# Decoder layer on eight cores: LayerNorms 1 and 2 turned to features by a transposing DMA instead of TensorE

**Profile.** The page is one execution under the profiler, slowest core; times in us unless marked ns, Lnnn a source line. Parts: engine busy times, 40 slices in busy tenths (PEclk is TensorE's granted clock), DMA queues, the critical chain, the costliest instruction groups (busy, mean ns, idle before and its releaser), DMA issues.

```text
span 2465.5 us, 33372 instructions; the slowest of 8 cores (2449.8 to 2465.5 us)
## 1 busy us (share of the span) xinstructions
PE 2363.3 (96%) x13297; PEld 1219.3 (49%) x13297; DVE 735.3 (30%) x1287; ACT 423.3 (17%) x962; POOL 142.1 (6%) x267
## 2 busy tenths in 40 slices
PE   6999999999999999989888688999999999999997
PEld 3664566546654665456555234444444444444443
DVE  0112211221112111687576356522211211121128
ACT  0000000000000000355555216100000000000024
POOL 2100000000000000000000000000000000000000
PEclk9999999999999999999999799999999999999999
DMA  9983444434434445136444363574444344434422
GB/s 143 200 166 58 82 69 66 67 67 73 69 52 71 75 69 84 33 120 88 87 91 85 68 142 65 87 116 72 88 69 83 67 82 78 76 71 84 84 75 120
DMA packets 54439, 212.13 MB, mean 86 GB/s; under 512 B 5648, under 2 KB 13200, under 8 KB 46224
## 3 DMA queue, kind: packets, MB, share of 16 engines
q0 software_dynamic: 42480, 165.21, 41.1%
q1 hardware_dynamic: 11808, 44.80, 5.8%
HBM read 360.43 MB, written 14.75 MB: 152 GB/s over the span
## 4 chain that ended last, share of the span: by engine, by line
PE 87%; DMA 5%; DVE 3%; issue 2%; ACT 2%; SPq 0%; POOL 0%; DVEq 0%; ACTq 0%; POOLq 0%
PE ps L203 57%; PE ps L256 25%; PE ps L447 2%; DMA hall_d<-area 2%; DMA r<-hall_d 2%; PE ps L384 2%; DMA xb<-xin 1%; ACT xb L526 1%; ACT area L516 0%; DVE xb L705 0%; SPq L1076 0%; DVE r L736 0%; DVE r L969 0%; DVE r L966 0%; PE ps L315 0%
## 5 line engine op out<-in xcount | busy, mean ns | idle before, releaser
L203 PE MATMUL ps<-xb,wring 128*128 128x384 bf16 (+3 forms) x8240 | 1486.1, 343 | 2.0 <-DMA wring<-wst 2.0
L203 PEld LDWEIGHTS ps<-xb,wring 128*128 128x128 bf16 x8240 | 805.4, 98 | 669.1 <-issue 10.3
L256 PE MATMUL ps<-area 128*128 128x512 bf16 x2904 | 630.2, 379 | 0.0
L744 DVE TENSOR_TENSOR area<-area,ps 128x384 bf16<-128x384 f32 (+1 forms) x220 | 133.7, 608 | 1152.2 <-PE ps L203 1152.2
L256 PEld LDWEIGHTS ps<-area 128*128 128x128 bf16 x2904 | 284.0, 98 | 340.7
L537 ACT ACTIVATE area<-ps 128x384 f32<-128x384 f32 (+1 forms) x220 | 117.4, 534 | 1654.6 <-PE ps L203 1639.7
L736 DVE SCALAR_TENSOR_TENSOR r<-ps,r 128x512 f32<-128x512 f32 x272 | 187.0, 690 | 370.9 <-PE ps L256 362.8
L997 POOL DMA_DIRECT2D wring<-wst x218 | 115.6, 532 | 1667.4 <-PE ps L203 1445.0
L447 PE MATMUL ps<-wring,area 128*128 128x512 bf16 x512 | 115.7, 387 | 12.4 <-DVE r L978 7.0
L447 PEld LDWEIGHTS ps<-wring,area 128*128 128x128 bf16 x512 | 50.3, 99 | 76.7 <-issue 21.1
L384 PE MATMUL ps<-r,area 128*32 128x512 bf16 x448 | 39.5, 515 | 29.5 <-DMA r<-hall_d 29.5
(11 more groups left out here) (103 smaller groups left out, 596.9 us busy)
## 6 DMA issues: line engine op xcount, KB each, us to landing
wring<-wst POOLq DMA_DIRECT2D x218, 512.0 KB, 6.2
area<-wdn POOLq DMA_DIRECT2D x31, 1408.0 KB, 11.8
r<-xrow SPq DMA_DIRECT2D x9, 1024.0 KB, 38.8
r<-hall_d SPq DMA_DIRECT2D x28, 263.0 KB, 5.2
y<-r SPq DMA_DIRECT2D x7, 1024.0 KB, 3.9
area<-vec SPq DMA_DIRECT2D x5, 1024.0 KB, 9.8
xb<-xin POOLq DMA_DIRECT2D x12, 384.0 KB, 25.2
parked<-r SPq DMA_DIRECT2D x4, 1024.0 KB, 4.3
```

Source lines behind the costliest of these rows:

```text
L203: mm = e.matmul(out, m.wring[:, w % NW, k, :], src(k), start=(k == 0), stop=(k == KC - 1))
L256: mm = e.matmul(m.ps[bank][:, :], m.hT[:, c, i * 128:(i + 1) * 128], m.dslot[slot][:, c, :], start=(c == 0), stop=(c == FB - 1))
L744: e.tensor_tensor(m.hT[:, c, t0:t0 + n], m.sil[:, i % 2, 0:n], m.ps[2 * (i % 2) + 1][:, 0:n], ALU.mult).then_inc(m.sem("dve_h%d" % f), 1)
```

**Old kernel.**

| | before |
|---|---|
| time, median of 3 runs | 2461.52 us (2460.93 to 2462.22) |
| profiled execution | 2466.52 us, span 2465.5 us on its slowest core |
| PE busy | 2363.3 us, 96% of the span |
| DVE busy | 735.3 us, 30% |
| ACT busy | 423.3 us, 17% |
| DMA queue of GpSimd | 41.1% of 16 engines |
| DMA queue of SyncE | 5.8% of 16 engines |
| transposes of L222 | 272, from 1030.3 to 1546.5 us, median 219 ns each |

**Computes.**

```python
def reference(x, ...):          # x (4, 2048, 2048); D_FF 5632; 16 query heads, 2 kv heads of 64
    x = layer_norm(ALPHA * x + 0.5 * swiglu_ffn(x, ffn1...), ln1_g, ln1_b)          # LayerNorm 1
    u = x @ w_in + b_in
    q, k, v, conv_in = split(u)
    attn_out = sliding_window_attention_with_sinks(q, k, v, attn_sinks)             # window 128
    conv_out = conformer_conv_group(conv_in, ...)     # GLU, depthwise conv of 31, LayerNorm, swish
    mixed = concatenate([attn_out, conv_out]) @ w_out + b_out
    x = layer_norm(ALPHA * x + mixed, ln2_g, ln2_b)                                 # LayerNorm 2
    return layer_norm(ALPHA * x + 0.5 * swiglu_ffn(x, ffn2...), ln3_g, ln3_b)

def layer_norm(x, g, b):
    return (x - mean(x)) * rsqrt(var(x) + 1e-5) * g + b
```

**Change tried.** The transposes leave TensorE. SyncE issues one transposing DMA per tile (512 KB, bfloat16) from `tn` straight into `xb`, and gain and bias are applied in place in `xb`: chunks 0 to 5 on ScalarE, 6 to 15 on VectorE. A `tn` buffer is free when its DMA has landed. In SyncE's queue the nine issues of LayerNorm 1 stand ahead of the rows `gb` and `bo`; the eight of LayerNorm 2 stand behind those of LayerNorm 2.

```diff
+NXA = 6
 def pe_tiles_normal(e, m, ln, n):
-    e.wait_ge(m.sem("act_xb" + ln), 8 * n)
-    e.wait_ge(m.sem("dve_xb" + ln), 8 * n)
-def pe_turn(e, m, ln, n):
-    if ln == "1" and n == 0:
-        e.wait_ge(m.sem("idb"), 16)
-    e.wait_ge(m.sem("act_tn" + ln), n + 1)
-    for b in range(2):
-        if n > 0:
-            e.wait_ge(m.sem(("act_xb" if b == 0 else "dve_xb") + ln), 8 * n)
-        for k in range(8):
-            mm = e.transpose(m.psb[b][:, k * 128:(k + 1) * 128],
-                             m.tn[:, n % 2, (8 * b + k) * 128:(8 * b + k + 1) * 128], m.idb[:, 0:128])
-        mm.then_inc(m.sem("pe_tr" + ln), 1)
+    e.wait_ge(m.sem("act_xb" + ln), NXA * n)
+    e.wait_ge(m.sem("dve_xb" + ln), (KC - NXA) * n)
...
-                if f == 1 and dq == 3 and tile >= LAG:
-                    pe_turn(e, m, "1", tile - LAG)
...
-        if dq == 3 and i - 1 >= LAG:
-            pe_turn(e, m, "2", i - 1 - LAG)
-    pe_turn(e, m, "2", 6)
     e.wait_ge(m.sem("dve_o"), 30)
     pe_pair(e, m, 2, 0)
-    pe_turn(e, m, "2", 7)
...
 def act_tn(e, m, ln, n):
     if n >= 2:
-        e.wait_ge(m.sem("pe_tr" + ln), 2 * (n - 1))
+        e.wait_ge(m.sem("turn%s_%d" % (ln, n % 2)), 16 * (n // 2))
...
 def act_xb(e, m, ln, n):
-    e.wait_ge(m.sem("pe_tr" + ln), 2 * n + 1)
-    for k in range(8):
-        e.activation(m.xb[:, k, i * 128:(i + 1) * 128], m.psb[0][:, k * 128:(k + 1) * 128], AF.Identity,
-                     bias=m.cst[:, bc + k:bc + k + 1],
+    e.wait_ge(m.sem("turn%s_%d" % (ln, n % 2)), 16 * (n // 2 + 1))
+    for k in range(NXA):
+        x = m.xb[:, k, i * 128:(i + 1) * 128]
+        e.activation(x, x, AF.Identity, bias=m.cst[:, bc + k:bc + k + 1],
                      scale=m.cst[:, gc + k:gc + k + 1]).then_inc(m.sem("act_xb" + ln), 1)
...
 def dve_xb(e, m, ln, n):
-    e.wait_ge(m.sem("pe_tr" + ln), 2 * n + 2)
-    for k in range(8, KC):
-        e.tensor_scalar(m.xb[:, k, i * 128:(i + 1) * 128], m.psb[1][:, (k - 8) * 128:(k - 7) * 128],
-                        m.cst[:, gc + k:gc + k + 1], m.cst[:, bc + k:bc + k + 1], ALU.mult,
+    e.wait_ge(m.sem("turn%s_%d" % (ln, n % 2)), 16 * (n // 2 + 1))
+    for k in range(NXA, KC):
+        x = m.xb[:, k, i * 128:(i + 1) * 128]
+        e.tensor_scalar(x, x, m.cst[:, gc + k:gc + k + 1], m.cst[:, bc + k:bc + k + 1], ALU.mult,
                         ALU.add).then_inc(m.sem("dve_xb" + ln), 1)
...
+def sp_turn(e, m, ln, n):
+    i = n if ln == "1" else n + 1
+    e.wait_ge(m.sem("act_tn" + ln), n + 1)
+    e.dma_start_transpose(out=m.xb[:, :, i * 128:(i + 1) * 128], in_=m.tn[:, n % 2, :]).then_inc(m.sem("turn%s_%d" % (ln, n % 2)), 16)
...
 def sp_program(e, m):
...
+    e.wait_ge(m.sem("pe_up1"), len(PAIRS[1]))
+    for n in range(9):
+        sp_turn(e, m, "1", n)
     e.wait_ge(m.sem("pe_dn1"), n_down(1, NFB))
     sp_row(e, m, m.gb[:, 0, :], V_G1)
     sp_row(e, m, m.gb[:, 1, :], V_B1)
     sp_row(e, m, m.bo[:, :], V_BO)
...
     sp_row(e, m, m.gb[:, 0, :], V_G2)
     sp_row(e, m, m.gb[:, 1, :], V_B2)
+    for n in range(8):
+        sp_turn(e, m, "2", n)
```

More of the change, by code:

```diff
@@ L393, in pe_program @@
     pe_ffn(e, m, 1)
-    pe_turn(e, m, "1", 7)
     it = -3
@@ L409, in pe_program @@
         pe_unit(e, m, w, m.ps[(j + 2) % 4][:, 0:n], lambda k: m.xb[:, k, t0:t0 + n], m.sem("pe_kvq"))
-        if j == 1:
-            pe_turn(e, m, "1", 8)
         if j == 17:
+            e.wait_ge(m.sem("idb"), 16)
             e.wait_ge(m.sem("act_kvq"), KVQ_AT[(1, 2)] + 1)
```

**After the run.** Change in run time: +0.86%.

The kernel became slower: ratio to before 1.0086, 95% interval 1.0056 to 1.0116. The compared runs took 2478.28, 2480.67 and 2489.6 us against 2460.93 to 2462.22 us.

A forecast was written before the change was run, and what follows sets the result against it. TensorE was taken to set the end almost everywhere, held by two LayerNorm handovers where the change acts. Gains of 3 us in LayerNorm 1 and 7 us in LayerNorm 2 summed to -10 us: 2452 us, range 2443 to 2492 us.

The forecast's parts named there:

- the price of one landing time for both handovers: Handovers of LayerNorm 1 and 2: one landing time, estimated at 5 us, was used for each tile's transposing transfer.
- the gain of 3 us in LayerNorm 1: After LayerNorm 1: last tile some 6 us earlier, gain rows 9.8 us later, so VectorE's affine passes gain only 3 us.
- A transfer of 512 KB lands in about 5 us: Both LayerNorm handovers: the added transfer per tile was estimated to land in 5 us, from plain transfers of 4.3 and 5.2 us.
- L: Time for the added 512 KB transfer per tile to land, estimated at 5 us; two tiles take about L + 4.7 us.
- The gain rows queue behind the last tile: SyncE's queue after LayerNorm 1: rows land 9.8 us later, last tile comes some 6 us earlier, affine passes gain 3 us.
- VectorE needs 5.3 us a tile in LayerNorm 1: LayerNorm 1: VectorE, estimated at about 5.3 us a tile, sets the pace, as transfer and ScalarE need 4.9 us.
- TensorE runs its projection unbroken: LayerNorm 2: without transposes in its queue TensorE does not wait; the second half of the tiles is ready some 7 us earlier.
- The strongest way to slower: Both handovers: transposing transfers land in 10 us, tiles take 7.3 us, losing 13 and 14 us; slower by over 0.2%: 0.35.

**Why the prediction was wrong.**

The forecast was 2452 us, a gain of 10 us, 3 in LayerNorm 1 and 7 in LayerNorm 2. The measured outcome is a loss: ratio 1.0086, some 21 us on the slowest core (0.0086 times 2461.5).

Two terms failed: the price of one landing time for both handovers, which left out the weight loads in flight in LayerNorm 2, and the gain of 3 us in LayerNorm 1, whose tiles came no earlier and whose rows came later than the sum had it.

The main cause: the transposing DMAs brought a second user to SyncE's queue and to the DMA engines at the two moments when others needed them. Behind LayerNorm 1 the rows of gain and bias for the residual queued behind nine transposes, and the passes that need them started 7 us late (1090.80 in place of 1083.68 us on core 5); with these rows issued ahead of the last two transposes those passes started where they had before the change (1083.7 us over eight cores, 1083.4 before), and the ratio was 1.006. Behind LayerNorm 2 four weight loads were in flight beside the transposes, which then landed in 15.2 us on core 5 and 24.4 us on core 1, against 4.4 us in LayerNorm 1; with those loads held until the transposes had landed the third to the eighth transpose on every core landed in 4.2 to 4.5 us, and the ratio was 1.003. With both edits together it was 0.9999.

Step by step:

- **A transfer of 512 KB lands in about 5 us.** Right where no weight load runs: median 4.4 us in LayerNorm 1. Wrong as one figure for both handovers, and this is the step that failed for LayerNorm 2. The sum carried L into a stage whose DMA share (0.41 from 1494 to 1555 us before, against 0.15 from 1021 to 1084 us in LayerNorm 1) it did not enter. The loads that TensorE's progress releases at the end of the output projection stood in the timeline of before (GpSimd issued four at about 1531 us), and freeing TensorE moved them earlier, to 1526 us on core 5, onto the transposes of tiles that were still to come. The Trainium skill, page "DMA: Bandwidth & Descriptors", section "Rules for kernel authors", says that spreading DMAs over several issuing engines brings no bandwidth, since all of them run on the same 16 engines and interleave. The trace agrees: the issues came from SyncE and GpSimd, and one transpose went from 4.4 to 15.2 us. Whether the engines alone make it wait, or also the queues, no run here shows.
- **The gain rows queue behind the last tile and land 9.8 us later, but the last tile is 6 us earlier, so 3 us are won.** The queue was seen, both of its numbers were off. The last of the three rows arrived 14.3 us after the first issue (1076.45 to 1090.80 us); 9.8 us was the median landing of one row among three, not of the last. And the last tile came 0.46 us earlier, not 6.
- **VectorE needs 5.3 us a tile in LayerNorm 1.** It took 6.34 us. Ten chunks read from `xb` took 2.32 us, eight from PSUM had taken 2.11 us: 0.23 against 0.26 us each. The rest of VectorE's tile takes 4.0 us (6.13 less 2.11), so 5.3 us would have needed ten chunks in 1.3 us; two more chunks at nearly the old price lengthened the tile instead. ScalarE's six chunks took 2.40 us against the 2.2 us assumed.
- **TensorE runs its projection unbroken and the second half of the tiles is ready 7 us earlier.** The first half is right: on core 5 the projection ran without a gap to its end at 1525.73 us. The second half came late: the third pair of FFN 2, which needs it, started 8.2 us later than before. With the loads held, the tiles still followed one another at 4.95 us (4.99 before), and the span from the end of the convolution was 1068.0 us against 1071.0 us before: the step was worth 3 us, not 7.
- **The strongest way to slower, 10 us a transfer in both handovers, 2489 us.** The number is near the measured runs by luck, the mechanism is not the one measured: LayerNorm 1's transfers took 4.4 us and its loss came from the rows' place in the queue. In LayerNorm 2 the slow landing is what happened, for a reason that the sentence did not name.

The late transposes also went with a lower clock. FFN 2 starts with pairs of 32 products. Granted clock of TensorE in the first and second pair after (core 5), by windows; the columns are busy us of PE, PEld, DVE, ACT, POOL, then PEclk, DMA share, GB/s:

```profile
1534.80:1544.40 9.60, 9.49 (x32) 3.60 (x32) 1.58 (x5) 1.96 (x2) 0.00 (x0) 0.74 1.10 200
...
1548.30:1558.00 9.70, 9.56 (x32) 3.62 (x32) 5.78 (x24) 9.63 (x17) 0.00 (x0) 0.74 0.56 108
```

and the second pair before:

```profile
1546.60:1553.50 6.90, 6.90 (x36) 3.13 (x34) 2.17 (x9) 3.31 (x9) 0.00 (x0) 1.00 0.01 2
```

and the third pair with both edits (the loads held, and the rows ahead of the last two transposes), behind a wait of 3.15 us:

```profile
1547.60:1554.50 6.90, 6.90 (x33) 3.12 (x34) 0.69 (x1) 0.60 (x1) 0.54 (x1) 1.00 1.00 159
```

The same 32 products took 6.90 us at full clock and 9.56 us behind an idle 4 us, at 0.74 on average between the two levels of 1.2 and 2.4 GHz. So the wait of 4.03 us and the lower clock behind it cost 6.7 us together there (4.03 + 9.56 - 6.90). After the change a wait stands ahead of each of the first three pairs, and all three ran at 0.72 to 0.74; before, one stood ahead of the first (0.83). Not every wait did this: behind the 3.15 us with both edits the clock was 1.00. With the weight loads held the first two pairs ran as one piece of 15.29 us.

**What to carry to other kernels.**

Work moved from an engine to DMA has no duration of its own: price it with what is in flight at that moment, and with the loads that the freed engine will release earlier. Before adding issues to a queue, list what stands behind them in program order and when it is needed; a moved load that a later stage waits for costs its full delay. Moving transposes off a busy TensorE pays only as much as the handover was held by them: once both losses were removed, 3 to 4 us on the average core in LayerNorm 2, none of it on the slowest core (ratio 0.9999), and nothing in LayerNorm 1, since statistics and affine chunks on VectorE and ScalarE kept almost the same pace.

**What the runs showed of the hardware.**

- A transposing DMA of 128x2048 bfloat16, SBUF to SBUF, lands in a median of 4.3 to 4.5 us when the DMA engines are free. SyncE's queue shows 1.8 to 2.1 us for its issue (median 2035 ns in LayerNorm 1 on core 5); behind the weight loads the issue itself took 10.9 us on core 5 and 19.3 us on core 1, so the issuing queue was held for that long. The Trainium skill, page "VectorE: DVE Perf Modes", section "The three transpose paths", gives 1309 ns for one 128x128 block by DMA; sixteen of them one by one would be 21 us as an estimate from that page. The measurement decides: one transfer of sixteen blocks takes 4.4 us.
- It moves as small packets: under 512 B there were 5648 before and 41008 after, 35360 more for 17 transfers, 2080 each. One transpose with nothing beside it keeps the 16 DMA engines over 90% busy for about 2.5 us, at 200 to 225 GB/s (weight loads held, core 5, 1521.8 to 1524.3 us); at the same share the three rows of gain and bias in the kernel before moved 284 to 459 GB/s.
- The two kinds of transfer do not suffer alike. On core 1 the four loads of the second batch had a median landing of 19.3 us (12.3 us on core 5) and the two transposes beside them 21.4 and 24.4 us: a transfer that takes 4.3 us alone took about as long there as the four loads. On all eight cores the first transpose issued after the third of these loads landed 1.7 to 1.8 us after the last of the four, and one issued behind the three rows (rows ahead of the last two transposes, core 5) landed 2.0 us after the last row. Whether packets, queues or bandwidth order them so was not tried and stays open.
- VectorE's in-place chunk of 128x128 bfloat16 in SBUF was little faster than the one that reads PSUM, 0.23 against 0.26 us at the pace of the row.
